# Order of matmuls in the weight-stationary product: two column tiles interleaved, or one after the other

## What was changed

In `products` the loop over pairs of column tiles becomes a loop over single tiles. Before, each k tile gave four matmuls: high of tile j, high of tile j+1, low of j, low of j+1, in two banks. Now one tile is finished for all the units handed in, with high and low in turn, before the next tile begins. The wait for a free bank is for each tile alone, and `tile_done` is signalled after each tile. `unit_taken` is signalled after the last tile, as before.

```diff
--- before.py
+++ after.py
@@ -1014,25 +1014,22 @@
 
                 for k in ks:
                     unit_there(blk, k)
-                for pair in range(0, BT, 2):
-                    js = (pair, pair + 1)
-                    b = {j: bank[blk.bank(j)] for j in js}
-                    w = {j: slice(P * cols[j], P * (cols[j] + 1)) for j in js}
+                for j in range(BT):
+                    b = bank[blk.bank(j)]
+                    w = slice(P * cols[j], P * (cols[j] + 1))
                     if ks[0] == 0:
-                        tile_free(blk, pair + 1)
+                        tile_free(blk, j)
                     for k in ks:
                         for i in range(UNIT_KT):
                             kt = UNIT_KT * k + i
                             final = k == blk.units - 1 and i == UNIT_KT - 1
-                            for j in js:
-                                pe.matmul(b[j][:], whi[:, blk.slot(k), i, w[j]], moving[:, kt, :], start=(kt == 0),
-                                          stop=False, skip_group_check=True)
-                            for j in js:
-                                done = pe.matmul(b[j][:, 0:S], wlo[:, blk.slot(k), i, w[j]], moving[:, kt, 0:S],
-                                                 start=False, stop=final, skip_group_check=True)
-                                if final:
-                                    done.then_inc(tile_done, 1)
-                        if pair == BT - 2 and k < blk.units - 1:
+                            pe.matmul(b[:], whi[:, blk.slot(k), i, w], moving[:, kt, :], start=(kt == 0), stop=False,
+                                      skip_group_check=True)
+                            done = pe.matmul(b[:, 0:S], wlo[:, blk.slot(k), i, w], moving[:, kt, 0:S], start=False,
+                                             stop=final, skip_group_check=True)
+                        if final:
+                            done.then_inc(tile_done, 1)
+                        elif j == BT - 1:
                             done.then_inc(unit_taken, 1)
 
             def products_by_tokens(blk, ks, standing, order=range(FT)):
```

## The program it belongs to

```python
for l in range(DEPTH):                          # DEPTH = 2
    h = rmsnorm(x, norm_mix[l])                 # x: 256 x 2048
    proj = h @ w_in[l]                          # 2048 x 6144: q, k, v, B, C, u
    q, k, v, gate_b, gate_c, u = jnp.split(proj, splits, axis=-1)
    ...                                         # rotary, differential attention, gated convolution
    x = x + jnp.concatenate([o_attn, o_conv], axis=-1) @ w_out[l]   # 2048 x 2048
    h = rmsnorm(x, norm_ffn[l])
    x = x + (jax.nn.silu(h @ w_gate[l]) * (h @ w_up[l])) @ w_down[l]  # 2048 x 5632, 5632 x 2048
return rmsnorm(x, norm_final)
```

## The kernel as it stood

| | |
|---|---|
| time, median of 3 runs | 2279.55 us (2276.09 to 2282.35) |
| profiled execution, time | 2279.55 us |
| profiled execution, span | 2277.8 us |
| TensorE matmul (PE) busy | 2237.7 us, 98% |
| TensorE weight load (PEld) busy | 1917.1 us, 84% |
| VectorE (DVE) busy | 1353.4 us, 59% |
| ScalarE (ACT) busy | 1082.7 us, 48% |
| GpSimd (POOL) busy | 137.7 us, 6% |
| HBM | 183 GB/s over the span |

### One profiled run, no edit

How to read it: one execution, slowest core, us unless ns; L and a number is a source line. 1 busy time by engine, 2 the same in 40 slices (tenths; PEclk the granted TensorE clock), 3 DMA queues, 4 the chain that set the end, 5 groups by cost and what they waited for, 6 DMA issues and landing times.

```text
span 2277.8 us, 29406 instructions
## 1 busy us (share of the span) xinstructions
PE 2237.7 (98%) x12016; PEld 1917.1 (84%) x12016; DVE 1353.4 (59%) x1836; ACT 1082.7 (48%) x1623; POOL 137.7 (6%) x186
## 2 busy tenths in 40 slices
PE   7999999999999999999999999999999999999998
PEld 6788878888888888888888888788888888888886
DVE  4666665565656566444456667656666665654443
ACT  5345555554545454444444555545445454544443
POOL 0032220000000000000001312200000000000000
PEclk9999999999999999999999999999999999999999
DMA  7555545656565555655556555455565656556552
GB/s 243 184 178 174 177 148 186 197 174 201 185 194 187 193 185 185 203 185 190 195 191 221 168 167 167 162 190 185 185 197 174 202 184 194 187 195 209 197 189 107
DMA packets 307848, 423.33 MB, mean 186 GB/s; under 512 B 13440, under 2 KB 194304, under 8 KB 307584
## 3 DMA queue, kind: packets, MB, share of 16 engines
q1 hardware_dynamic: 304880, 414.30, 55.4%
q0 software_dynamic: 1536, 4.20, 0.7%
q10 hardware_dynamic: 1296, 2.94, 0.4%
HBM read 415.10 MB, written 2.10 MB: 183 GB/s over the span
## 4 chain that ended last, share of the span: by engine, by line
PE 95%; ACT 1%; POOL 1%; DVE 1%; DMA 1%; issue 1%; ACTq 0%; SPq 0%; DVEq 0%
PE bank L1028 41%; PE bank L1031 20%; PE bank L1054 11%; PE bank L1055 10%; PE bank L1056 10%; POOL ev L378 1%; ACT whi L423 1%; PE bank L1093 1%; PE bank L1072 0%; PE bank L1116 0%; DVE wlo L647 0%; DMA raw<-w_in_dram 0%; PE bank L1102 0%; ACT unused_squares L442 0%; POOL o_ms L369 0%
## 5 line engine op out<-in xcount | busy, mean ns | idle before, releaser
L1028 PE MATMUL bank<-xg,whi 128*128 128x512 f32 x4096 | 1295.9, 398 | 14.9 <-DVE wlo L647 7.8
L647 DVE TENSOR_TENSOR wlo<-raw,whi 128x1024 fp32r<-128x1024 f32 x784 | 957.2, 1229 | 585.9 <-ACT whi L423 583.3
L423 ACT ACTIVATE whi<-raw 128x1024 fp32r<-128x1024 f32 x784 | 817.8, 1059 | 712.3 <-PE bank L1031 411.6
L1031 PEld LDWEIGHTS bank<-xg,wlo 128*128 128x128 f32 x4096 | 771.7, 188 | 182.7
L1031 PE MATMUL bank<-xg,wlo 128*128 128x256 f32 x4096 | 807.0, 278 | 0.0
L1028 PEld LDWEIGHTS bank<-xg,whi 128*128 128x128 f32 x4096 | 626.0, 189 | 18.6 <-issue 6.9
L1054 PE MATMUL bank<-whi,hidden 128*128 128x512 f32 x704 | 274.9, 391 | 2.5 <-DVE wlo L647 2.5
L1056 PE MATMUL bank<-whi,hidden 128*128 128x512 f32 x704 | 274.5, 390 | 0.0
L1055 PE MATMUL bank<-wlo,hidden 128*128 128x512 f32 x704 | 274.4, 390 | 0.0
L431 ACT ACTIVATE ev<-bank 128x256 f32<-128x256 f32 x256 | 84.2, 381 | 244.1 <-PE bank L1031 244.1
L654 DVE TENSOR_TENSOR ev<-bank,ev 128x256 f32<-128x256 f32 x224 | 84.7, 420 | 161.6 <-ACT ev L431 161.6
(11 more groups left out here) (96 smaller groups left out, 1031.9 us busy)
## 6 DMA issues: line engine op xcount, KB each, us to landing
raw<-w_in_dram SPq DMA_DIRECT2D x192, 512.0 KB, 4.8
raw<-w_gate_dram SPq DMA_DIRECT2D x176, 512.0 KB, 3.6
raw<-w_up_dram SPq DMA_DIRECT2D x176, 512.0 KB, 4.6
raw<-w_down_dram SPq DMA_DIRECT2D x176, 512.0 KB, 4.5
raw<-w_out_dram SPq DMA_DIRECT2D x64, 512.0 KB, 4.7
swapped<-qk POOLq DMA_DIRECT2D x32, 128.0 KB, 2.7
resid<-x_dram SPq DMA_DIRECT2D x4, 512.0 KB, 9.6
final_gain<-gain_dram ACTq DMA_DIRECT2D x1, 1024.0 KB, 5.1
```

The source lines that it names most:

```text
L423: act.activation(whi[:, blk.slot(k)], raw[:, slot, half * UNIT_KT:(half + 1) * UNIT_KT, :], ACT.Copy).then_inc(hi_ready, 1)
L647: dve.tensor_tensor(wlo[:, blk.slot(k)], raw[:, slot, half * UNIT_KT:(half + 1) * UNIT_KT, :], lo_bits(whi[:, blk.slot(k)]), ALU.subtract) ...
L1028: pe.matmul(b[j][:], whi[:, blk.slot(k), i, w[j]], moving[:, kt, :], start=(kt == 0), stop=False, skip_group_check=True)
L1031: done = pe.matmul(b[j][:, 0:S], wlo[:, blk.slot(k), i, w[j]], moving[:, kt, 0:S], start=False, stop=final, skip_group_check=True)
```

## Measured

Slower: a run takes 0.65% more time than it did.

The changed kernel took 2294.04 us (median of 5 runs, 2291.73 to 2296.20) against 2279.55 us: ratio 1.0065, 95% interval 1.0050 to 1.0082, so it is slower by 0.65%, about 15 us. The granted clock is not the reason: at the same mean granted clock of 0.997, executions of the kernel before took 2277.8 to 2280.1 us and two of the changed kernel 2293.9 and 2294.0 us.

A forecast was written before the change was run, and what follows sets the result against it. TensorE was taken to bound the kernel. An expected gain of 3 to 6 us from the matmul order and about 1 us from earlier evictions, with the later unit release off the path, led to 2275 us, range 2255 to 2297 us.

The forecast's parts named there:

- What bounds the kernel: Whole kernel: TensorE, 95% of the chain of waits; its own waits for split weights only 7.8 and 2.5 us.
- The step that failed: Steady gate/up group of four: 693 ns against 681 at the other form's rate, so order worth at most 12 ns, 25 us.
- a rate which the order leaves alone: Long and short matmuls: the excess has the same proportion in both, which speaks for a rate independent of order.
- The 3 to 6 us of gain: Matmuls of the changed loop: expected small gain from the new order, 3 to 6 us.
- Counting the loads beside short matmuls: Weight loads in the changed loop: half run beside a short matmul, as before; used to argue for a small gain.
- The supposed gain from fewer changes of the bank: Changed loop: if changing bank at each matmul makes the excess, some 20 us return, time 2260 us; faster overall 0.38.
- The way to the slower side that was named: Long matmul waits for the short one on its columns: 5 ns for each of 4096, 20 us, 2300 us; slower overall 0.20.
- The terms at block ends: Block ends: earlier evictions gain about 1 us; a joint pair's first unit released 0.7 us later, off the path.
- The 1 us put on the earlier evictions: Block ends: tiles finish one by one, so evictions start earlier; about 1 us, since waits there are small already.

## Looking back

### Why the change made the kernel slower, and where the prediction was wrong

The change replaced, in the products with standing weights, the order long, long, short, short (512, 512, 256, 256 moving columns; two tiles in two banks) by long, short, long, short (one tile after the other, one bank). The forecast was a small gain, 2275 us; it took 2294.04 us against 2279.55, ratio 1.0065 (1.0050 to 1.0082). The time lay inside the range of 2255 to 2297 us; the direction was wrong.

**The main cause** is the order of long and short matmuls alone: in turn, most pairs step by 353 ns instead of 348 to 349. The rest of the change is worth 0.2% at most. A run of the new loop, tile after tile in one bank, but with two long and two short matmuls, took 2278.79 us, ratio 0.9991 (0.9981 to 1.0000). A run of the old pair loop in which only the order became long, short, long, short took 2296.97 us, ratio 1.0075 (1.0060 to 1.0090). By the starts in the traces a pair of one long and one short took 348.8 ns before and 352.9 ns after; 4.1 ns for each of 4096 pairs are 17 us, and the span grew by 15.7 us.

The price is not one of each turn from long to short, however. In the changed kernel some 3460 pairs, nearly all of gate/up among them, stepped by about 353 ns, and some 550 in the very same order by about 347 ns, less than before. The two paces are two repeating patterns of the steps, and a stretch keeps its own: 207 pairs without a break at 346.7 ns in one place, 1367 at 353.3 in another, both at granted clock 1.00. By an estimate from these two paces, those 2734 pairs of gate/up at 346.7 ns would have saved 18 us, and the kernel would have taken some 2276 us, a little less than before. So the loss comes from the order together with the slower pattern into which gate/up fell with it; what chooses the pattern is not shown.

**What bounds the kernel** was read rightly: TensorE had 95% of the chain of waits before and after, and its waits for split weights were 7.8 us and are 7.7 us. A change of the order of matmuls shows in the time almost one to one.

**The step that failed** was this: the group of four was read as 693 ns, 12 ns more than the same columns at the rate of the down projection, and the prediction took these 12 ns as the most that the order could mean in the rate, and only as something to win. (The 693 ns came from three groups in rows of two decimals; over longer stretches the group took 697 ns, so the excess was 16.) It then argued that the excess was a rate which the order leaves alone, as half of the weight loads would run beside a short matmul in either order. The measured group went from 698 ns (2 x 348.8) to 706 ns (2 x 352.9): the order matters, and the kernel before didn't stand at the bad end of it. The 3 to 6 us of gain had no working behind them. Counting the loads beside short matmuls gave no information; both orders have one for each pair, and they differ by 4 ns a pair.

**The supposed gain from fewer changes of the bank** (to 2260 us) isn't there. With two long and two short matmuls in one bank a pair took 349.2 ns, with a bank change at each matmul 348.8. With long and short in turn and another bank at almost each matmul the longer alternating stretches fell into the same pattern as in the changed kernel, and that kernel took 2289.18 us, ratio 1.0038 (1.0023 to 1.0053).

**The way to the slower side that was named** had nearly the right time, 2300 us, for a wrong reason: that a long matmul waits for the short one which has just written the same columns. In the old pair loop with long and short in turn, a long matmul always follows one in the other bank, and the kernel took 2296.97 us all the same.

**The terms at block ends** were right in being small. Evictions by ScalarE waited less for TensorE (224.8 us against 244.1), and its split waited more for buffers to come free (454.0 against 411.6); neither came back as a wait of TensorE. The 1 us put on the earlier evictions is too small to be seen; the run with the new loop and the old order of lengths bounds all these terms together, at 0.9981 to 1.0000 of the time before.

**What lies under the alternation** is only partly known. The number of standing columns takes part in it: with 64 instead of 128 of the high weights in each load of the changed kernel, so that half of the high sums' rows are left out, a pair took 342.1 ns on average and the kernel 2251.50 us. With the low weights halved it was 347.8 ns and 2270.43 us. Whether the shorter load does it or the fewer rows that the matmul writes is not shown, as the edit changes both. The Trainium skill, "TensorE: Matmul & The Clock Gate", section "Step-by-step: what each phase is for", says that loading the next weights takes no read bandwidth from the running matmul. These runs change the load and the matmul together, so they neither confirm nor refute that sentence. But the obvious reading, a load too long to hide behind a short matmul, fails: the kernel before with both loads cut to 64 columns took 2282.90 us and 349.9 ns a pair, no better than with whole loads, and the changed kernel with loads as short had short matmuls that stepped by 113 ns. And with four long and four short in turn it was 351.3 ns and 2289.01 us, where fewer turns should have been better if each turn had a price. What the traces show is that the steps settle into repeating patterns (six matmuls in 1060 ns after, eight in 1394 ns before) whose mean lies between 340 and 353 ns a pair and changes with the order, with the standing columns, and from stretch to stretch in one kernel. Why one pattern is shorter than another stays open.

### What to carry to other kernels

Where matmuls of two lengths run back to back at full clock, their order is a parameter of its own, worth some 1% of their time: measure a few orders and keep the best, since neither the count of loads beside short matmuls nor the number of turns between lengths foretold which it was. Separate such an order from the loop structure around it before judging either: here the loop by single tiles cost nothing, and the order inside it cost everything. Measure the whole kernel and not one excerpt of a timeline: the same order ran at 347 ns a pair in some stretches and at 353 in others. And when the steps exceed what the same columns take elsewhere in the kernel, the difference may grow as well as shrink when the order changes, so a forecast should put a price on both sides.

### What the runs showed of the hardware

At full granted clock (2.4 GHz) 512 moving columns of this data took 227 ns from start to start in the down projection, and with 64 standing columns in each load of the changed kernel the steps were a constant 227 and 113 ns for 512 and 256 columns, against 213 and 107 ns for one column per cycle. At 1.2 GHz the steps were 427 and 213 ns, just one column per cycle: the excess is there at the fast clock alone. The Trainium skill, "TensorE: Matmul & The Clock Gate", section "Wait — 56ns, not 53.3ns?", has N / 1.2 GHz cold, with which these steps agree, and N / 2.4 GHz plus about 2.5 ns warm, from which an estimate for 512 columns is 215.8 ns; here it is 227, and the excess is proportional to the columns (14 and 6 ns), not fixed. A stretch of the changed kernel with a granted clock of 0.50, first the window's row (busy us with counts as above, granted clock, DMA share, GB/s), then its last matmuls:

```profile
46.60:50.10 3.50, 3.50 (x12) 2.92 (x12) 1.43 (x4) 0.00 (x0) 2.03 (x4) 0.50 0.74 177
...
48.86 0.63 PE L1026 MATMUL bank<-xg,whi 128*128 128x512 f32 x1
49.29 0.41 PE L1028 MATMUL bank<-xg,wlo 128*128 128x256 f32 x1
49.50 0.63 PE L1026 MATMUL bank<-xg,whi 128*128 128x512 f32 x1
49.93 0.41 PE L1028 MATMUL bank<-xg,wlo 128*128 128x256 f32 x1
```

A pair takes 0.64 us there, 427 and 213 ns. The second thing not expected: 64 instead of 128 standing columns in every load of the two-and-two products won nothing (2282.90 us, against 2279.55 for the kernel with whole loads), while in the one-and-one order it won 42 us (2251.96 against 2294.04). The third: one order of matmuls, in one kernel at one granted clock, has two steady paces, 346.7 and 353.3 ns a pair.
